# Two transformer blocks: ScalarE's centre taps and VectorE's convolution taps put at later steps of the up-projection

## What was changed

ScalarE's `centre_gate`, `centre_val` and `activate` go from the step of P4, the step of P3 and the step after P3 to the steps P4 + 1, P3 + 1 and P4 + 3, behind that step's `weight_high`. VectorE's gate taps go from the step of P3 to P4 + 2, the value taps from P3 + 1 and P3 + 2 to P3 + 2 and P3 + 3, the product from P3 + 3 to P3 + 4, all behind that step's `weight_low`. What of the last pair falls behind the end of the loop runs inside the first steps of the down-projection, behind the weight halves for two steps later. In the first block the load of the meta rows is issued before the last pair's store and waits for an earlier step.

```diff
@@ Down.scalar / Down.vector
             if i + 2 < self.total:
                 self.high(act, i + 2)
+            if i in self.up.last_scalar:
+                self.up.last_scalar[i]()
             self.scalar_slice(act, p, n)
...
             if i + 2 < self.total:
                 self.split(dve, i + 2)
+            if i in self.up.last_vector:
+                self.up.last_vector[i]()
@@ DownToMerge
+    def load_early(self, pool):
+        pool.wait_ge(*self.up.acc_done.at(self.up.p2_free))
+        pool.dma_start(self.m_rows[0:META, :], self.k.ins["meta_tokens_2"]).then_inc(self.meta["landed"], 16)
+
     def gpsimd(self, pool):
         s = self.meta
         pool.wait_ge(*self.up.acc_done.at(self.up.steps))
-        pool.dma_start(self.m_rows[0:META, :], self.k.ins["meta_tokens_2"]).then_inc(s["landed"], 16)
@@ mixer_out_to_ffn
-    late_at = {i: index["P3", i - 1] + 1 if i else first_late for i in range(KF)}
+    behind = lambda kind, d, s: next((i for i in range(KF) if index[kind, i] + d == s), None)
@@ gpsimd
+            if m == KF - 1:
+                after.load_early(pool)
@@ scalar
-            if s >= first_late and i and s == late_at[i]:
-                activate(i - 1)
+            for action, last, d in ((centre_gate, "P4", 1), (centre_val, "P3", 1), (activate, "P4", 3)):
+                j = behind(last, d, s)
+                if j is not None:
+                    action(j)
...
-            elif kind == "P4":
-                centre_gate(i)
-            elif kind == "P3":
-                centre_val(i)
-        activate(KF - 1)
+        up.last_scalar = {0: lambda: centre_val(KF - 1), 1: lambda: activate(KF - 1)}
@@ vector
-            at = s - late_at[i] if s >= first_late else None
...
-            if at == 1 and i:
-                val_tap(i - 1, 2)
-            elif at == 2 and i:
-                product(i - 1)
             if s + 3 < STEPS:
                 weight_low(dve, s + 3)
             elif s + 3 < STEPS + 2:
                 after.split(dve, s + 3 - STEPS)
-            if at == 0 and i:
-                val_tap(i - 1, 0)
-            elif kind == "P3":
-                gate_taps(i)
+            for action, last, d in ((gate_taps, "P4", 2), (first_val_tap, "P3", 2), (last_val_tap, "P3", 3), (product, "P3", 4)):
+                j = behind(last, d, s)
+                if j is not None:
+                    action(j)
...
-        val_tap(KF - 1, 0)
-        val_tap(KF - 1, 2)
-        product(KF - 1)
+        up.last_vector = {0: lambda: gate_taps(KF - 1), 1: lambda: first_val_tap(KF - 1), 2: lambda: last_val_tap(KF - 1),
+                          3: lambda: product(KF - 1)}
```

More of the change, by code:

```diff
@@ L2224, in load_first @@
                        self.k.g_dram[r0:r1, :, 0:PART].rearrange("n p c -> p n c")).then_inc(self.first_landed[j], 16)
+    def load_early(self, pool):
+        pass
     def load_part(self, pool, p):
@@ L3896, in gate_taps, with first_val_tap, last_val_tap @@
             tap(i, True, 2).then_inc(tapped_g.sem, 1)
-        def val_tap(i, q):
+        def first_val_tap(i):
             dve.wait_ge(*centred_v.at(i + 1))
-            last = tap(i, False, q)
-            if q == 2:
-                last.then_inc(tapped_v.sem, 1)
+            tap(i, False, 0)
+        def last_val_tap(i):
+            tap(i, False, 2).then_inc(tapped_v.sem, 1)
         def product(i):
```

## What the kernel has to compute

```python
def conv_ffn(h, p):                                   # first block
    u = dwconv(h @ p['w_up'], p['ffn_conv']) + p['ffn_conv_b']      # 3 taps along positions
    val, gate = jnp.split(u, 2, axis=-1)
    return (val * jax.nn.silu(gate)) @ p['w_down']
...
    up = centred_dwconv(h2 @ w_up[l], conv_w_ffn[l], conv_b_ffn[l])  # second block
    a, v = jnp.split(up, 2, axis=-1)
    ffn_out = (jax.nn.gelu(a) * v) @ w_down[l]
```

## Baseline

| What | Value |
|---|---|
| time, median of three | 3629.73 us |
| profiled execution, time / span | 3632.43 / 3630.7 us |
| TensorE busy (matmul) | 3383.2 us, 93% |
| VectorE busy | 2333.9 us, 64% |
| ScalarE busy | 1581.6 us, 44% |
| TensorE waiting for `mix_w_split` (L3455), 1500 to 1960 us | 25.0 us, 36 times |
| TensorE waiting for `mix_x_gate` (L3879), 1500 to 1960 us | 17.8 us, 14 times |
| the same two, 2910 to 3380 us | 19.0 us, 28 times; 18.7 us, 15 times |
| TensorE waiting for the meta rows' DMA, at 1951.92 us | 2.53 us |
| start of two consecutive products (L3907) | 1614.95, 1635.15 us |
| one centre tap (L3718, L3727) / one outer tap (L3889) / product (L3907) | 1.25 / 1.28 / 1.23 us |

### Its profile

How to read it: one execution, slowest core, us unless ns; L and a number is a source line. 1 busy time by engine, 2 the same in 40 slices (tenths; PEclk the granted TensorE clock), 3 DMA queues, 4 the chain that set the end, 5 groups by cost and what they waited for, 6 DMA issues and landing times.

```text
span 3630.7 us, 73105 instructions
## 1 busy us (share of the span) xinstructions
PE 3383.2 (93%) x30711; PEld 3056.4 (84%) x30711; DVE 2333.9 (64%) x3705; ACT 1581.6 (44%) x2735; POOL 299.1 (8%) x423
## 2 busy tenths in 40 slices
PE   7999899999989989888898999999999988899999
PEld 4787679888877867666678999899999988898999
DVE  5477768787747746777776785232225777777666
ACT  4566654444327745433334564111124433334454
POOL 2000000000000001111110111000001111111110
PEclk9999999999879999999999999999999999999999
DMA  6233452323222135455545764111115455554775
GB/s 241 78 126 121 138 192 89 105 82 115 77 63 63 42 93 159 93 114 120 127 114 181 264 220 153 30 33 44 47 47 161 114 110 118 118 133 107 266 243 163
DMA packets 400352, 444.99 MB, mean 123 GB/s; under 512 B 20083, under 2 KB 327766, under 8 KB 400024
## 3 DMA queue, kind: packets, MB, share of 16 engines
q1 hardware_dynamic: 323592, 318.04, 28.4%
q0 software_dynamic: 76432, 122.26, 13.6%
HBM read 357.29 MB, written 82.94 MB: 121 GB/s over the span
## 4 chain that ended last, share of the span: by engine, by line
PE 38%; DVE 13%; DVEq 4%; issue 4%; ACT 3%; DMA 2%; ACTq 0%; POOL 0%
PE psum L2846 4%; PE psum L2847 4%; PE psum L2848 4%; PE psum L3623 4%; PE psum L3625 4%; PE psum L3624 4%; PE psum L2369 4%; PE psum L2371 4%; PE psum L2370 4%; DVE mix_u_val L3889 3%; DVE mix_u_gate L3889 2%; DVE mix_w_split L3455 2%; ACT mix_w_split L3450 2%; DVEq L3469 2%; DMA down_w_raw<-in_w_down 1%
## 5 line engine op out<-in xcount | busy, mean ns | idle before, releaser
L2235 DVE TENSOR_TENSOR down_w_lo<-down_w_raw,down_w_hi 128x1024 fp32r<-128x1024 f32 x228 | 270.4, 1186 | 439.1 <-ACT down_w_hi L2209 437.0
L2209 ACT ACTIVATE down_w_hi<-down_w_raw 128x1024 fp32r<-128x1024 f32 x228 | 234.7, 1029 | 566.9 <-PE psum L2848 328.4
L3455 DVE TENSOR_TENSOR mix_w_split<-mix_w_raw,mix_w_split 128x512 fp32r<-128x512 f32 x372 | 255.9, 689 | 286.3 <-ACT mix_w_split L3450 286.2
L2369 PE MATMUL psum<-down_ghi,down_w_hi 128*128 128x256 f32 x1408 | 403.1, 286 | 13.9 <-DVE down_glo L2240 13.7
L2371 PE MATMUL psum<-down_glo,down_w_hi 128*128 128x256 f32 x1408 | 398.3, 283 | 0.0
L2370 PE MATMUL psum<-down_ghi,down_w_lo 128*128 128x256 f32 x1408 | 398.1, 283 | 0.0
L3623 PE MATMUL psum<-mix_t_hi,mix_w_split 128*128 128x258 f32 (+1 forms) x1056 | 344.7, 326 | 31.9 <-DVE mix_w_split L3455 28.0
L3450 ACT ACTIVATE mix_w_split<-mix_w_raw 128x512 fp32r<-128x512 f32 x372 | 227.4, 623 | 329.3 <-DVE mix_w_raw L3471 236.0
L3624 PE MATMUL psum<-mix_t_hi,mix_w_split 128*128 128x258 f32 (+1 forms) x1056 | 339.0, 321 | 0.0
L3625 PE MATMUL psum<-mix_t_lo,mix_w_split 128*128 128x258 f32 (+1 forms) x1056 | 338.8, 321 | 0.0
L2369 PEld LDWEIGHTS psum<-down_ghi,down_w_hi 128*128 128x128 f32 x1408 | 270.1, 192 | 16.0 <-DVE down_glo L2240 15.5
(11 more groups left out here) (499 smaller groups left out, 8495.3 us busy)
## 6 DMA issues: line engine op xcount, KB each, us to landing
down_w_raw<-in_w_down SPq DMA_DIRECT2D x176, 512.0 KB, 4.3
mix_w_raw<-in_w_up SPq DMA_DIRECT2D x252, 256.0 KB, 3.9
mix_w_raw<-in_w_up POOLq DMA_DIRECT2D x88, 256.0 KB, 7.0
g_scratch<-mix_u_val POOLq DMA_DIRECT2D x44, 512.0 KB, 4.1
down_w_raw<-in_w_in SPq DMA_DIRECT2D x36, 512.0 KB, 4.0
down_g_part<-g_scratch POOLq DMA_DIRECT2D x6, 2816.0 KB, 16.8
rw_operands<-step_set SPq DMA_DIRECT2D x16, 1024.0 KB, 6.3
mod_w<-in_w_mod POOLq DMA_DIRECT2D x32, 512.0 KB, 5.8
```

The source lines that it names most:

```text
L2235: last = self.nc.vector.tensor_tensor(self.lo[s][:, 0:w], self.raw[s][:, 0:w], self.hi[s][:, 0:w].bitcast(F32), ALU.subtract)
L2369: nc.tensor.matmul(out, w_hi[:, w], g_hi[:, :], start=(n == 0 and c % 2 == 0), stop=False, skip_group_check=True)
L3455: nc.vector.tensor_tensor(ring[s % 4][:, 1, :], raw[tile(s) % RAWS][:, :], ring[s % 4][:, 0, :].bitcast(F32), ALU.subtract).then_inc(w_low ...
```

## Measured

Faster: a run takes 3.0% less time than it did.

The kernel takes 3519.95 us (median of four runs, 3516.93 to 3523.43) against 3629.41 us: a ratio of 0.9696, with a 95% interval of 0.9679 to 0.9712.

The account below looks back on a forecast made before the run. The prediction took TensorE to be waiting on VectorE's chain, held by ScalarE's order, with TensorE narrowly the limit afterwards. Its sum was 3629.7 - 63 (up-projections) - 9 (hand-overs) = about 3557 us, range 3537 to 3590.

Parts of the forecast that it names:

- the forecast's first step: Up-projections' late steps: rounding ahead of the centre tap removes both 1.83 us VectorE waits, 3.7 of 20.2 us per pair.
- the up-projection's term: Up-projections' second part, both blocks: of TensorE's 79 us idle, 60 to 65 us won; 63 in the sum.
- its own sum for VectorE's waits: First 280 us up-projection stretch, 14 pairs: VectorE's removed waits add up to about 51 us, against TensorE's 36.6 us idle.
- The discount for a thin margin: Up-projections: VectorE's 16.5 us a pair against TensorE's 17.4, first two pairs short, so only 60 to 65 of 79 us.
- The hand-over: Start of each down-projection: split ahead of the last pair's taps, meta rows' load earlier; 9 of 14.3 us won.
- The part that was credited: Up-projections: later gate taps, value taps and product spread VectorE's surplus over steps with few takes; no separate size.
- The rival that was named: Up-projections: taps ahead of takes hold PSUM banks and early splits back, about 10 us slower, 3640 us; slower 0.03.

## Looking back

### Why the forecast had the direction and the mechanism right, and the size wrong

**The main cause.** In the kernel before, ScalarE stood in its centre taps, waiting for the row they need, while the rounding of the next weight stood behind them in its order of work. VectorE waited up to 1.83 us for that rounding, 41 times in the 280 us (14 pairs) from 1500 to 1780 us, 55.3 us in all, and fell behind; TensorE then waited for weights and for takes (VectorE's combining of finished PSUM results). Of the 41 waits 28 are of 1.83 us, as many as there are centre taps. One of them, in VectorE's and ScalarE's rows (start, duration, instruction, idle before):

```profile
1620.05 0.69 DVE L3881 TENSOR_TENSOR mix_x_gate<-mix_x_gate,psum 128x512 f32<-128x512 f32 x1
...
1620.77 1.25 ACT L3718 ACTIVATE mix_u_gate<-mix_x_gate,prm 128x1024 f32<-128x1024 f32 x1 [1.54 <-DVE mix_x_gate L3881]
1621.92 0.62 ACT L3450 ACTIVATE mix_w_split<-mix_w_raw 128x512 fp32r<-128x512 f32 x1
```

VectorE finishes the gate row, ScalarE does the centre tap and only then rounds, and VectorE's next low half starts at 1622.57 us, after 1.83 us without work. In the changed kernel the rounding stands ahead:

```profile
1601.68 0.63 ACT L3460 ACTIVATE mix_w_split<-mix_w_raw 128x512 fp32r<-128x512 f32 x1 [0.25 <-PE psum L3637]
...
1604.54 0.69 DVE L3891 TENSOR_TENSOR mix_x_gate<-mix_x_gate,psum 128x512 f32<-128x512 f32 x1
1605.14 0.68 DVE L3465 TENSOR_TENSOR mix_w_split<-mix_w_raw,mix_w_split 128x512 fp32r<-128x512 f32 x1
...
1605.26 1.25 ACT L3730 ACTIVATE mix_u_gate<-mix_x_gate,prm 128x1024 f32<-128x1024 f32 x1 [2.95 <-DVE mix_x_gate L3891]
```

ScalarE still waits for the row, 2.95 us here, but VectorE's low half follows the row without a wait. With ScalarE's three placements alone (both centre taps and the activation) the kernel went from 3632.97 to 3534.62 us, and 98.1 of the 102.1 us that the change takes from the two up-projection stretches were won. That the reordering would take these waits away was the forecast's first step, and it holds, though not to the last: 18.2 us of them are left in the same 280 us, seven of the long ones among them, and TensorE no longer waits for a weight behind them.

**The step that failed: the size of the up-projection's term.** The forecast read TensorE's loss as span less busy time, 79 us over the late steps of the two up-projections, and counted 60 to 65 of it as won. These two stretches became 102.1 us shorter, more than all the idle time that had been read. In the half of the first stretch where short and long pairs alternate, 14 pairs took 282.9 us from product to product before and 240.2 after: 42.7 us were won where the forecast had stopped at the 36.6 us of idle time in its 280 us, though its own sum for VectorE's waits gave 51. Two errors stand behind this.

- Busy time held waiting. The two traces run the same matmuls, yet TensorE's busy time fell from 404.97 to 392.15 us in the first stretch and from 410.08 to 396.30 in the second, 26.6 us in all. The granted clock does not explain it: it reads 0.99 before and after in the first, 1.00 before and after in the second. The rows around one wait of the kernel before show it (TensorE's timeline: start, duration, instruction, idle before).

```profile
1611.97 0.40 PE L3624 MATMUL psum<-mix_h,mix_w_split 128*128 128x512 f32 x1
1612.20 0.39 PE L3625 MATMUL psum<-mix_h,mix_w_split 128*128 128x512 f32 x1
1614.13 0.50 PE L3623 MATMUL psum<-mix_t_hi,mix_w_split 128*128 128x512 f32 x1 [1.54 <-DVE mix_w_split L3455]
1614.47 0.40 PE L3624 MATMUL psum<-mix_t_hi,mix_w_split 128*128 128x512 f32 x1
1614.70 0.40 PE L3625 MATMUL psum<-mix_t_lo,mix_w_split 128*128 128x512 f32 x1
```

  Matmuls start 0.23 us apart, but each is shown for 0.40 us, so that the last one before a wait covers the first 0.16 us of the lost time. Two starts lie 1.93 us apart, 1.70 more than the pace, where 1.54 us of idle time are shown, and the next start comes 0.34 us later, 0.11 more: 0.27 us beyond the idle time. At 0.2333 us, the mean distance of undisturbed starts, the first stretch's 1656 matmuls need 386.3 us; it took 451.8 and 398.6, so 65.5 us lay beyond the pace before and 12.3 after, of which the waits show 46.6 us (52 waits) and 6.3 us (5 waits) as idle. The 12.8 us by which busy time fell are 0.27 us for each of the 47 waits that went. The Trainium skill, "Perfetto Trace Analysis", section "Tensor Engine Instruction (MATMUL, LD_WEIGHTS)", says that TensorE's end times are estimated from the instruction's size and an SBUF delay, and not observed. The trace agrees: these matmuls are given about 0.40 us (0.50 right after the wait), however closely the next one follows.

- The discount for a thin margin was not due. It came from setting VectorE's 16.5 us a pair against 17.4 us of TensorE. The 17.4 was busy time with waiting in it: at 0.2333 us a matmul, the 144 matmuls of a five-step and a seven-step pair are 33.6 us, 16.8 a pair. By that alone the margin would have been thinner still, but VectorE's 16.5 was too high as well: it took the two long waits off the 20.2 us and left the rest of VectorE's idle time in. After the change, products two pairs apart start at 1602.61, 1637.29 and 1671.59 us, 34.7 and 34.3 us for two pairs, against 40.7 before (1614.95 to 1655.63). TensorE's 33.6 us fill these nearly, and VectorE is busy for 29.8 of the 34.7 us, 14.9 a pair: TensorE sets the pace nearly alone there.

**The hand-over was undersized too.** TensorE had waited 5.94 and 5.81 us at the two hand-overs and 2.53 us for the load of the meta rows, 14.3 in all, of which the forecast counted nine, as the moved taps still cost VectorE its time. The two down-projections became 10.0 and 8.5 us shorter, 18.5 together: 14.1 of idle time and 4.4 of busy time. The taps in the first steps hardly made TensorE wait: 0.5 and 0.4 us in the first down-projection's first 80 us. And the waits had cost more than themselves. Before the change, TensorE's granted clock around them, in steps of 5 us, was this (columns: us, busy times with counts, PEclk, DMA share, GB/s):

```profile
1930.00:1935.00 5.00, 5.00 (x37) 4.64 (x36) 3.46 (x5) 1.24 (x1) 0.00 (x0) 1.00 0.64 209
1935.00:1940.00 5.00, 2.57 (x22) 2.36 (x21) 3.46 (x4) 3.32 (x4) 0.00 (x0) 0.97 0.00 1
1940.00:1945.00 5.00, 1.49 (x7) 1.49 (x8) 4.91 (x7) 2.63 (x5) 1.07 (x2) 0.50 0.30 107
1945.00:1950.00 5.00, 4.39 (x31) 4.19 (x30) 1.40 (x2) 0.81 (x1) 2.45 (x3) 0.84 0.96 289
1950.00:1955.00 5.00, 3.08 (x23) 3.06 (x24) 1.56 (x2) 0.70 (x3) 0.00 (x0) 0.84 1.01 361
1955.00:1960.00 5.00, 5.00 (x38) 5.00 (x38) 1.86 (x3) 2.91 (x6) 0.90 (x1) 0.82 1.02 363
```

The clock fell twice. In the 5.94 us without work, which ended at 1943.51 us, it went to 0.50, the lower of its two levels (1.2 of 2.4 GHz), and the first matmuls behind the wait ran at it (0.50 from 1943.5 to 1946.5 us); then it was back at the upper level. After the second wait, 2.53 us for the meta rows until 1951.92 us, it read 0.50 once more from 1953.4 to 1956.8 us. In the changed kernel it reads 1.00 over the first 40 us of the down-projection. The busy time of the two down-projections fell by 2.2 us each with it. With the changed kernel's last pair put back ahead of the down-projection, the time was 3537.97 us where the whole change has 3519.95, the wait was back at 4.43 and 4.27 us, and the two stretches were 5.9 and 8.5 us longer.

**The part that was credited and brought little.** The forecast also said that the later places of VectorE's taps spread its surplus over steps with few takes. Alone, with ScalarE as it was, they made the kernel slower, 3669.21 against 3632.97 us: the second value tap then stands ahead of the take of step P5, whose PSUM bank TensorE needs for step P3, and TensorE's wait for such takes rose from 17.8 to 41.6 us, while its wait for weights fell from 25.0 to 10.4. About half of the loss lies in longer busy time at a lower granted clock (0.95 against 0.99 in the first stretch). The rival that was named, taps ahead of takes holding PSUM banks, is thus real; it shows only where VectorE is kept behind by ScalarE, as in the changed kernel the waits for takes are 6.3 us. On top of ScalarE's order the later places are worth 1.0 and 1.7 us in the two traces, too little to call a gain.

**What was given back.** Between the two parts, from the first down-projection's end to the second up-projection's late steps, the changed kernel's trace is 4.9 us longer. The instructions are the same. From 2784.2 to 2809.2 us, with TensorE busy throughout, its granted clock reads 0.73, where the kernel before had 0.93 over the like 25 us; the difference, 0.20 of 25 us, is 5.0 us, about the whole loss. In the traces of the three other runs (ScalarE's part alone, VectorE's part alone, the last pair put back) the same part took 695.4, 697.5 and 695.5 us, between the 693.5 before and the 698.4 after. Whether the change has to do with it was not tried.

### What to carry to other kernels

On an engine that works in order, put what another engine waits for ahead of what itself must wait: the same instructions in another order were worth 2.6% here, and moving the consumer's work without it made things 1.0% worse. Size a term by the distance of matmul starts against their steady pace, not by span less busy time, when the matmuls overlap in the trace. And where an engine is to become the limit, work out its need from the pace, not from a busy time that holds its waits.

### What the runs showed that was not expected

Each wait of TensorE in the first up-projection cost about 0.27 us more than the idle time shown; with 52 waits shown that is some 14 us. Around the two waits at the first hand-over, 5.94 and 2.53 us, TensorE's granted clock read 0.50 twice, and the down-projection's busy time was 2.2 us longer than without them. And moving VectorE's taps lost 36 us in all with ScalarE's instructions in their old places, and won 1.0 and 1.7 us in the two stretches with them in the new.
